# Column sums of fifteen norms on 32 array columns per quarter of the tokens

## The edit

Fifteen of the twenty norms n0 to n4 (n0 of token tiles 2 and 3, n1, n3 and n4 of tiles 0 to 2, n2 of all four) get their sums in another way. In place of a matmul for each chunk, four matmuls take four chunks at once: the i-th has a 128x32 matrix of ones, streams the i-th quarter of the tokens of all four chunks (4 x 128 columns), and writes partitions 32i to 32i+31 of the bank. Two such sets make a norm. VectorE then adds the four chunk sums of each token (128x512 to 128x128), ScalarE makes the inverse norm of 128x128, and four transfers on SyncE's queue copy one partition of each quarter to all 128 partitions of the 128x512 tile that the scaling reads. The scaling steps that wait for it come one place later in the list. The sums of the other five norms, and of the latents, stay as they were.

```diff
+def by_quarters(nm):
+    return nm[0] in ("n1", "n3", "n2", "n0", "n4") and nm not in (("n0", 0), ("n0", 1), ("n1", 3), ("n3", 3), ("n4", 3))
...
 def closing(nm, n):
     out = [[] for _ in range(n)]
     out[0] = [("sq", nm, 6, 2), ("sqm", nm, 4, 2)]
-    out[1] = [("sqm", nm, 6, 2)]
-    out[2] = [("fin", nm)]
+    out[1] = [("sqm", nm, 6, 2), ("fin", nm)]
     for c in range(8):
-        out[3 + c * (n - 3) // 8].append(("sc", nm, c))
+        out[4 + c * (n - 4) // 8].append(("sc", nm, c))
     return out
...
-            if kind == "sqm":
+            if kind == "sqm" and by_quarters(st[1]):
+                if st[2] in (0, 4):
+                    continue
+                st = ("sums", st[1], st[2] // 4)
+                if st[2] == 0:
+                    bk.take("nb", ("norm", st[1]))
+            elif kind == "sqm":
...
-        return [[q[0:1], q[1:2] + m[0:1], q[2:3] + m[1:2]], [q[3:4] + m[2:3], m[3:4], [("fin", nm)]],
-                [sc[0:3], sc[3:6], sc[6:8]], []]
+        return [[q[0:1], q[1:2] + m[0:1], q[2:3] + m[1:2]], [q[3:4] + m[2:3], m[3:4] + [("fin", nm)], []],
+                [[], sc[0:2], sc[2:4]], [sc[4:6], sc[6:8]]]
...
+        quarters = Mem("quarters", 512)
...
+        def sums_of(sq_step):
+            _, nm, c0, n = sq_step
+            return ("sums", nm, c0 // 4) if by_quarters(nm) else ("sqm", nm, c0, n)
...
-                if kind == "sqm":
+                if kind == "sums":
+                    _, nm, r = st
+                    halves = [("sq", nm, 4 * r, 2), ("sq", nm, 4 * r + 2, 2)]
+                    pe.wait_ge(*cb_in.at("cb"))
+                    if r == 0:
+                        bank_free(("norm", nm))
+                    pe.wait_ge(*act_done.at(halves[1]))
+                    four = sq.at(0, 4 * TT).rearrange("p (c n) -> p c n", c=4)
+                    for i in range(4):
+                        ins = q.matmul(bank(("norm", nm), 0, TT, 32 * i, 32 * i + 32), ones[:, 0:32],
+                                       four[:, :, i * 128:(i + 1) * 128], start=(r == 0), stop=(r == 1))
+                    ins.then_inc(*pe_done.up(st))
+                elif kind == "sqm":
...
                     if sq_no[st] >= 2:
-                        act.wait_ge(*pe_done.at(("sqm",) + sq_of[sq_no[st] - 2][1:]))
+                        act.wait_ge(*pe_done.at(sums_of(sq_of[sq_no[st] - 2])))
...
                 elif kind == "fin":
                     nm = st[1]
+                    if by_quarters(nm):
+                        small = quarters.at(0, 128, F32)
+                        act.wait_ge(*dve_done.at(("read", ("norm", nm))))
+                        q.activation(out=small, in_=small, func=AF.Ln, bias=ccol_eps, scale=1.0 / D).then_inc(
+                            *act_done.up(("ln", nm)))
+                        act.wait_ge(*act_done.at(("ln", nm)))
+                        q.activation(out=small, in_=small, func=AF.Exp, scale=-0.5).then_inc(*act_done.up(st))
+                        continue
...
-                if kind == "sc":
+                if kind == "fin" and by_quarters(st[1]):
+                    nm = st[1]
+                    if quick_before[nm] is not None:
+                        dve.wait_ge(*spread.at((quick_before[nm], 3)))
+                    dve.wait_ge(*pe_done.at(("sums", nm, 1)))
+                    q.tensor_reduce(out=quarters.at(0, 128, F32), in_=bank(("norm", nm)).rearrange("p (c n) -> p n c", c=4),
+                                    op=ALU.add, axis=mybir.AxisListType.X).then_inc(*dve_done.up(("read", ("norm", nm))))
+                elif kind == "sc":
                     _, nm, c = st
-                    dve.wait_ge(*act_done.at(("fin", nm)))
+                    dve.wait_ge(*(spread.at((nm, 3)) if by_quarters(nm) else act_done.at(("fin", nm))))
...
+                elif kind == "fin" and by_quarters(st[1]):
+                    nm = st[1]
+                    before = fin_before.get(st)
+                    sp.wait_ge(*act_done.at(st))
+                    if before is not None:
+                        sp.wait_ge(*dve_done.at(("sc", before, 7)))
+                    for i in range(4):
+                        row = quarters.at(0, 128, F32, 32 * i, 32 * i + 1)
+                        q.dma_start(out=rsb.at(512 * i, 128, F32), in_=bass.AP(row.tensor, row.offset, [list(row.ap[0]), [0, 128], [1, 128]])
+                                    ).then_inc(*spread.up((nm, i), 16))
```

More of the change, by code:

```diff
@@ L432, in build_once @@
         turned = [signal("turned_%d" % i) for i in range(NTT)]
+        spread = signal("spread")
         out_done = signal("out_done")
@@ L590, in tensor @@
                 kind = st[0]
-                if kind == "sqm":
+                if kind == "sums":
+                    _, nm, r = st
+                    halves = [("sq", nm, 4 * r, 2), ("sq", nm, 4 * r + 2, 2)]
+                    assert sq_no[halves[1]] == sq_no[halves[0]] + 1
+                    pe.wait_ge(*cb_in.at("cb"))
[8 more added lines that the diff above has]
+                elif kind == "sqm":
                     _, nm, c0, n = st
@@ L823, in scalar @@
                     act_done.after[st] = act_done.value
+        quick = [st[1] for st in steps if st[0] == "fin" and by_quarters(st[1])]
+        quick_before = dict(zip(quick, [None] + quick))
         fin_before, fin_last = {}, {}
```

## What the kernel has to compute

```python
def rms_norm(x, g):
    xf = x.astype(jnp.float32)
    y = xf * lax.rsqrt(jnp.mean(xf * xf, axis=-1, keepdims=True) + EPS)
    return (y * g.astype(jnp.float32)).astype(x.dtype)
...
h = x
for layer in range(2):
    hn = rms_norm(h, attn_norm[layer])                    # n0 (layer 0), n2 (layer 1, shared with the kv input norm)
    h = h + (short_conv_mixer(hn, ...) if layer == 0 else mla_attention(hn, ...))
    h = h + conv_ffn(rms_norm(h, ffn_norm[layer]), ...)   # n1 (layer 0), n3 (layer 1)
    if layer == 0:
        kv = shared_kv(h, ...)
return rms_norm(h, final_norm)                            # n4
```

## The kernel as it stood

| | |
|---|---|
| time, median of 3 runs | 1579.42 us (1579.21 to 1581.54) |
| the profiled execution's own time | 1578.35 us |
| span of its slowest core (core 7) | 1576.8 us (cores: 1569.4 to 1576.8) |
| granted TensorE clock, mean | 0.993 to 0.996 on all cores |
| TensorE matmul busy | 1528.8 us, 97% |
| VectorE busy | 1097.8 us, 70% |
| ScalarE busy | 561.7 us, 36% |
| chain of waits that ended last | TensorE 94%, DMA 3%, VectorE 2%, issue 1% |
| the sums' matmuls (line 599, 128x512, x180) | 55.2 us busy, 389 ns each |

### Profiler output for the unedited kernel

One profiled execution on the slowest core, in us unless ns is written; L12 is line 12 of the kernel. 1 busy time (PEld: TensorE's weight loads), 2 busy tenths in 40 slices (PEclk: granted clock), 3 DMA queues, 4 the chain that ended last, 5 costly groups with the idle time before them and its releaser, 6 DMA issues.

```text
span 1576.8 us, 23640 instructions; the slowest of 8 cores (1569.4 to 1576.8 us)
## 1 busy us (share of the span) xinstructions
PE 1528.8 (97%) x8088; PEld 735.1 (47%) x8088; DVE 1097.8 (70%) x1875; ACT 561.7 (36%) x1009; POOL 85.8 (5%) x117
## 2 busy tenths in 40 slices
PE   5899999999999999999899999999999999999996
PEld 1344444444444444444356666644444444444442
DVE  3686657877778997776666555336877777777777
ACT  3221124322222222255556666743422222222243
POOL 0000000030300000000000000100000000000000
PEclk9999999999999999999999999999999999999998
DMA  9721312331313121201111111430421312131105
GB/s 197 156 41 21 60 41 36 59 74 27 54 27 61 34 51 24 41 1 35 37 19 27 21 21 21 61 61 12 71 40 27 54 19 50 27 54 27 28 1 213
DMA packets 47460, 76.10 MB, mean 48 GB/s; under 512 B 19504, under 2 KB 21296, under 8 KB 46320
## 3 DMA queue, kind: packets, MB, share of 16 engines
q0 software_dynamic: 25600, 47.45, 19.1%
q1 hardware_dynamic: 21744, 27.14, 6.0%
HBM read 107.61 MB, written 8.39 MB: 74 GB/s over the span
## 4 chain that ended last, share of the span: by engine, by line
PE 94%; DMA 3%; DVE 2%; issue 1%; ACT 0%; DVEq 0%; SPq 0%; ACTq 0%; POOLq 0%
PE ps L636 39%; PE ps L651 19%; PE ps L610 10%; PE ps L627 7%; PE ps L738 4%; PE ps L720 4%; PE ps L722 4%; PE ps L666 3%; PE ps L599 2%; PE ps L687 2%; DMA sb_W<-w_in 1%; DMA sb_h<-xT 1%; PE ps L705 1%; PE ps L695 1%; DVE sb_h L869 1%
## 5 line engine op out<-in xcount | busy, mean ns | idle before, releaser
L636 PE MATMUL ps<-sb_A,sb_W 128*128 128x512 bf16 x2816 | 629.7, 379 | 0.0
L636 PEld LDWEIGHTS ps<-sb_A,sb_W 128*128 128x128 bf16 x2816 | 275.5, 98 | 332.3
L651 PE MATMUL ps<-sb_B,sb_W 128*128 128x512 bf16 x1408 | 329.5, 379 | 0.0
L851 DVE TENSOR_TENSOR sb_h<-ps,sb_h 128x512 f32<-128x512 f32 x384 | 259.9, 687 | 70.1 <-PE ps L627 49.0
L793 ACT ACTIVATE sb_E<-sb_E,sb_cst 128x512 f32<-128x512 f32 x176 | 127.1, 722 | 323.5 <-DVE sb_E L925 323.5
L651 PEld LDWEIGHTS ps<-sb_B,sb_W 128*128 128x128 bf16 x1408 | 137.7, 98 | 166.1
L786 ACT COPY sb_Dg<-ps 128x512 f32<-128x512 f32 x176 | 103.1, 586 | 271.7 <-PE ps L636 267.6
L919 DVE TENSOR_SCALAR sb_E<-sb_Dg,sb_cst 128x512 f32<-128x512 f32 x176 | 86.3, 490 | 145.5 <-ACT sb_Dg L786 145.1
L610 PE MATMUL ps<-sb_A,sb_W 128*128 128x512 bf16 x768 | 172.2, 385 | 10.8 <-DMA sb_W<-w_in 10.6
L925 DVE SCALAR_TENSOR_TENSOR sb_E<-sb_Dg,sb_cst,sb_E 128x512 f32<-128x512 f32 x176 | 132.7, 754 | 18.4
L922 DVE SCALAR_TENSOR_TENSOR sb_E<-sb_Dg,sb_cst,sb_E 128x512 f32<-128x512 f32 x176 | 132.5, 753 | 18.4
(11 more groups left out here) (91 smaller groups left out, 1006.1 us busy)
## 6 DMA issues: line engine op xcount, KB each, us to landing
sb_W<-w_up POOLq DMA_DIRECT2D x44, 512.0 KB, 5.4
sb_W<-w_down POOLq DMA_DIRECT2D x10, 1024.0 KB, 11.1
sb_W<-w_in POOLq DMA_DIRECT2D x8, 768.0 KB, 8.5
sb_h<-xT SPq DMA_DIRECT2D x3, 2048.0 KB, 12.4
outT<-sb_h SPq DMA_DIRECT2D x3, 2048.0 KB, 6.3
sb_h<-xT SPq DMA_DIRECT2D x4, 512.0 KB, 9.0
sb_W<-w_out POOLq DMA_DIRECT2D x1, 2048.0 KB, 17.7
sb_W<-w_o POOLq DMA_DIRECT2D x8, 256.0 KB, 9.8
```

Source lines behind the costliest of these rows:

```text
L636: ins = q.matmul(bank(st), wv[:, k, half, :], As(k, tt), start=(k == 0), stop=(k == 7))
L651: ins = q.matmul(bank(st), dn_slot(gi)[:, j - GROUPS[gi][0], oc * 128:(oc + 1) * 128], ab(j, tt), start=((gi, j) == todo[0]), stop=((gi, j ...
L851: q.tensor_tensor(out=H(oc, tt), in0=bank(product), in1=H(oc, tt), op=ALU.add).then_inc(*dve_done.up(("read", product)))
```

## Forecast, written ahead of the run

The prediction took TensorE to bound the kernel in the stages touched. Ten norms gaining 10 us, less about 1 us lost in five others, gave about 9 us less: 1570 us, range 1559 to 1584.

## Measured

Change in run time: +6.0%.

The changed kernel takes 1675.01 us (median of 4 runs, 1672.77 to 1677.44) against 1579.42 us before (median of 3): slower, by a ratio of 1.0602, 95% interval 1.059 to 1.0615, or some 96 us. Runs in which the cores of one die were slowed, which happened now and then with the kernel before and two of the experiments too (the longest took 1849 us), are left out of every time in this document. All cores of the changed kernel are alike (1656.9 to 1671.7 us in the profiled run), and their mean granted TensorE clock is 0.967 to 0.972.

A forecast was written before the change was run, and what follows sets the result against it.

The forecast's parts named there:

- the transfers of a norm take 2.0 us and are hidden behind three output chunks: In down1 and down0's first two tiles: sums, reduction (about 0.7), Ln, Exp and a 2.0 us transfer hide behind 3.9 us.
- ten of the fifteen norms lie where VectorE has slack and gain about 1 us each: n0 (2 norms), n1 and n3 (6), two n2 norms beside the latents: VectorE has slack, 10 us gained in all.
- the 3 us forecast: In w_out and w_o: the six norms of n1 and n3 were taken to gain 1.0 us each.
- the eight sums of a norm cost TensorE 1.73 us, and strips save about 1.0 of it: Per changed norm: two sets of four cost 0.43 us side by side; gain 0.65 to 1.3 us, taken as 1.0.
- nothing is gained where VectorE is at its limit, with 12.5 us a tile and the transfer hidden: In down1 and down0's first two tiles: period 12.31 us before, 12.5 after; five norms gain nothing, may lose 1 us.
- The way to the other side that was named, strips that don't run side by side: Each set takes four matmul times plus emptying, later scalings cost VectorE's stages microseconds: about 1586 us; slower had chance 0.22.

## Review

### Why the prediction was wrong

The main cause: each of the sixty transfers reads one SBUF partition 128 times, and reads of one partition pass at only 23 to 31 GB/s. So four transfers of 64 KB took about 10 us from the ready inverse norm to the first scaling (747.2 to 757.33 in down0), VectorE stood 100.3 us in fifteen waits for them, and TensorE waited behind it for the squares. Reading the same values from 32 partitions instead, with packets, bytes, queue and destination as they were, brought the kernel from 1675.0 to 1595.2 us, and with no transfers at all it took 1576.7 us.

The forecast was 1570 us, 9 us faster; the kernel became 96 us slower. Its steps one by one:

- That the transfers of a norm take 2.0 us and are hidden behind three output chunks: the step that failed. The price came from a row of the kernel before, a move of 64 KB that lands in 2.0 us and still does. That move reads 32 partitions and not one over and over, and 2.0 us is the price of one transfer, where the change needs four in a row. The right term was about 10 us, five times the one used, and against it there were three output chunks, 3.9 to 5.2 us, to hide it. Size was equal in both rows; what the source's access pattern does was not read from the diff, though it stands there (one partition, a step of 0, a count of 128). The Trainium skill, "SBUF — State Buffer", Door 1: The DMA port swizzle, says that each partition lies behind one of 16 ports, with 435 GB/s over all of them; for one port that is 27 GB/s, by estimate. This case's traces agree: 23 to 31 GB/s. They also speak against a limit of each partition by itself: where the source goes from partition 0 to 32, and from 64 to 96, the rate stays near 27 GB/s, and only around the change from 32 to 64 it rises. That fits a port; no run put it to the test. That four in a row cost more than one could be read before the run: the kernel before issues those moves in fours too, and the move that waits for all four starts 4.0 us after the first (SyncE in the timeline of the kernel before):

```profile
727.58 2.47 SPq L1138 DMA_DIRECT2D sb_A<-sb_W  x4
731.54 0.51 SPq L1141 DMA_DIRECT2D sb_W<-sb_W  x1
```

- That ten of the fifteen norms lie where VectorE has slack and gain about 1 us each: wrong for the same reason. With the real transfers w_out grew from 61.3 to 70.5 us, w_o from 60.7 to 71.5, the latents' stage from 58.7 to 73.7. With the transfers out, or read from 32 partitions, w_out and w_o gained 2.6 us each, close to the 3 us forecast. n0 had no slack even then: its stage was 8.1 us longer than before with the transfers out, because the later scalings reach into the next tile's first matmuls, which waited 5.0 us for them and ran at a lower granted clock afterwards (0.61 over 3 us behind one such wait). A stage whose consumer comes right behind the norm was put among the idle ones.
- That the eight sums of a norm cost TensorE 1.73 us, and strips save about 1.0 of it: right. A set of four strips keeps TensorE for 0.34 us, so a norm goes from 1.73 to 0.68, and putting full-width sums back in the kernel without transfers cost 11.9 us over fifteen norms. The Trainium skill, "TensorEngine Tiling (Array Packing)", Key Properties, says that different tiles of the array run in parallel and that a change of tiling mode drains the array; the trace agrees on the first, and 0.34 us against the 0.216 of one matmul leaves at most 0.12 us a set for the second and the starting together.
- That nothing is gained where VectorE is at its limit, with 12.5 us a tile and the transfer hidden: this held only without the transfers, at 12.25 us. It was 15.0 us with transfers from 32 partitions and 21.65 with the real ones, since the wait for them stands in VectorE's order ahead of the additions and scalings of the tile. Even from 32 partitions four transfers took 4.1 us from first issue to use, twice the price.
- The way to the other side that was named, strips that don't run side by side, was not the one that came.

By the medians the 96 us divide thus: the new order, reduction and later scalings +9.3 (without transfers, with full-width sums), the strips -11.9, transfers from 32 partitions +18.5, the reading of one partition +79.8. TensorE's clock is part of the last: its mean on the slowest core was 0.984 with transfers from 32 partitions and 0.969 with those from one, and after a wait of 9.7 us in down1 it ran at the lower level, 1.2 GHz (granted clock 0.51 over 5 us). The profiles of the two kernels' slowest cores separate the parts roughly: TensorE stood idle 126.1 us in place of 69.9 (1593.5 less 1523.6), so 56 us are waiting, and the same 8088 matmuls kept it busy 22.0 us longer (1545.6 less 1523.6), which is the clock's part, by estimate.

### What to carry to other kernels

Price a transfer by its access pattern and by the number of them in a row, not by its bytes: a broadcast from one partition is another thing than a move between many, and where a strip holds the value in 32 partitions anyway, read them all. A saving on the busiest engine counts only as far as the chain that now feeds it fits into the work ahead of its user; add that chain up from the last input to the first use, with each hop at its measured price. Where engines take steps in a fixed order, a late input also holds up everything listed behind it, here the additions that the next squares needed.

### What the runs showed of the hardware

- Four 64 KB transfers reading one partition each moved at 23 to 31 GB/s while the 16 DMA engines showed a share of some 0.65; the same packets from 32 partitions each peaked at 178 GB/s, and the median landing went from 6.9 to 2.1 us.
- In fours that read partitions 0, 32, 64 and 96 in this order the rate rose, to some 100 GB/s, only around the change from 32 to 64. This speaks for a limit that 0 and 32 share, and 64 and 96; it was not tested.
- Issue is held back as well: with one source partition the four issues took 3.9 us in most norms, and 2.4 us with 32. With a store of 2 MB under way, in down1, they took 7.1 to 7.2 us and 3.9 us.
- Four matmuls of 512 columns on 32 array columns each took 0.34 us together, up to the next full-width one, against 0.216 us for one full-width matmul at the same clock.
